# Half of the gate logits computed among the filter steps and kept in DRAM, filter taps in bf16 thirds, and modulation in another order, in an eight-core backbone kernel

## The chip, the cores and the metric

The kernel runs on the eight cores of one Trainium2 chip. All cores run the same program on their own 1280 tokens (ten tiles of 128); nothing is exchanged between them. The metric is the device time in microseconds of the slowest core.

## What is computed

One layer of a diffusion backbone. The weights are shared by all tokens; the modulation comes from a condition vector.

```python
mod = silu(c) @ w_ada + b_ada                      # shift, scale, gate, twice
h = rmsnorm(x, g_pre_m) * (1.0 + scale_m) + shift_m
proj = h @ w_in                                    # hyena 3x1024, q k v g 4x1024, gate logits 2x2048
k = filter MLP(positions) -> taps (L, 2, 2, 1024) * exp(-t*|decay|), normalised, to frequencies
y_hy = x2 * fftconv(x1 * fftconv(v, k0), k1)       # order-2 long convolution
y_ret = groupnorm(retention(q, k, v)) * silu(g)    # 8 heads, both directions
merged = sigmoid(g_hy) * (y_hy @ w_br_hy) + sigmoid(g_ret) * (y_ret @ w_br_ret)
x = x + gate_m * rmsnorm(merged @ w_out, g_post_m)
x = x + gate_f * rmsnorm(ConvFFN(rmsnorm(x) * (1 + scale_f) + shift_f), g_post_f)
```

The filters depend on positions and filter weights alone, not on x.

## The kernel before

Everything stays on a core. Weights come from DRAM as fp32 and are cast to bf16 by the transfer into a ring of 1 MB slots. All these transfers are issued on the pool (GpSimd) queue in one planned order (wplan): pump issues the next entry as soon as its slot's last user has released it (w_rel) and its phase is open. x tiles, constants and scratch go over the sp queue. A helper class records every operation with the buffers it reads and writes and places the waits; each engine runs its instructions in the order of the program. weave interleaves several generators into one program order, a few operations at a time in proportion to given counts. PSUM has eight banks; a matmul that starts a new sum in a bank waits until all readers of the old contents are done.

The stages, in order:

1. Filter stage. mlp makes the hidden layer h2T of the filter in fp32. Then for eight channel blocks cb, f1(cb) makes the taps and f2(cb) turns them into frequencies. f1 has ten rounds tt: hmm(tt+1) is the tap's fp32 matmul (L814) into bank 6 or 7, env (L829) the decay on ScalarE, then on VectorE the product H (L839) and the sum s_bf (L843), on ScalarE the absolute value (L842), on GpSimd the difference d_bf (L844), and nrm (L823) adds up the norm of the round before. f2 has five rounds: products of 128x256 (L870, L875) into banks 3 and 4, a copy Cs on ScalarE (L878), four Kst operations on VectorE (L882); its result goes to DRAM (kscr). f1_end (L854, L855) opens each step and writes the norm to nscr. f2(cb) and f1(cb+1) are woven; f1(0) stands alone in the first stretch. Step 0 to 7 below means cb.

2. side(...) is woven in as well. It holds the first eight modulation blocks (mod_acc, L756: sixteen matmuls over two wada tiles; mod_fin: a copy of the row on ScalarE, L761, four small fp32 matmuls, L763, an addition on VectorE), the ten x tiles (x_front: square and scale; x_trans and x_evac: transposes into hT) and the modulation of hT by token group (modulate, L802, on VectorE and GpSimd in turn). plan_ says which step holds which: first stretch block 0 and tiles 0, 1; step 0 block 1, tiles 2, 3; step 1 blocks 2, 3, tile 4; step 2 block 4, tile 5; step 3 blocks 5, 6, tile 6; step 4 block 7, tile 7; step 5 tile 8, group 0; step 6 tile 9, group 1; step 7 group 2 and the retention tables.

3. Retention, eight heads. ret_A(h) does q, k, v, g of ten tiles (L1037, two wqkvg tiles of weights per head, banks 0 and 1 in turn) and one modulation block between tiles 5 and 6, in the same banks. It is woven with ret_B(h-1): states(n) puts the products of k and v into bank 4 or 7 (L1092, L1094) and VectorE runs the chain over them (L1106); scores, out, norm and to_yret (L1191, bank 7) follow. The ring has five slots here: the order is two wqkvg, two wada, and so on.

4. Hyena, eight blocks: hy_A (L1299) makes the projections and a modulation block, hy_B the two convolutions.

5. Merge (L1482, L1490): for n of 16, for three token groups, 2 x 16 matmuls of gate logits from hT, a sigmoid on ScalarE, 2 x 8 matmuls of the branches, two products and a sum on VectorE.

6. Output projection (L1528), up-projection with convolution (L1601), down-projection (L1681).

## Time and profile before

| | us |
|---|---|
| median of three runs | 3158.73 |
| lowest, highest | 3158.67, 3186.83 |
| span of the profiled execution (slowest core) | 3156.0 |
| TensorE busy in it | 2764.7 (88%) |
| VectorE, ScalarE, GpSimd busy | 1420.3, 985.5, 205.0 |

The profiled execution is a single run. Its time is the span of the slowest core; its busy times are sums over all stages, so what a change in one stage is worth has to be read from that stage's stretch. The granted clock is the share of TensorE's 2.4 GHz that the chip gave: 0.50 is 1.2 GHz throughout, 1.00 is 2.4 GHz, and what lies between is a stretch that had both.

### The profile page before, as it was taken

To read this page: it belongs to the slowest core of one execution; us is meant where nothing else is said; L and a number is where in the kernel's file an instruction comes from. 1 tells how busy PE (TensorE), PEld (TensorE's weight loads), DVE (VectorE), ACT (ScalarE), POOL (GpSimd) and SP (SyncE) were. 2 spreads that over 40 slices of the span, in tenths; PEclk is the share of its full clock that TensorE was granted. 3 is DMA by queue.
4 is the path that set the end of the run, shared out by engine and by line. 5 is a ranking of instruction groups with operands and counts; after the bars stand their busy time and mean duration, and the time that the engine had idled before them with its cause. 6 is when DMAs were issued, how large, how long until landed. Compare 5 with 4: busy or idle time off the path is not lost.

```text
span 3156.0 us, 42133 instructions; the slowest of 8 cores (3115.1 to 3156.0 us)
## 1 busy us (share of the span) xinstructions
PE 2764.7 (88%) x14667; PEld 1456.5 (46%) x14904; DVE 1420.3 (45%) x3006; ACT 985.5 (31%) x1989; POOL 205.0 (6%) x320
## 2 busy tenths in 40 slices
PE   6777767888877878679999998899999999999988
PEld 2444333434444444445555544455555555544434
DVE  5445534546566666642222145555555555500112
ACT  3444334455532222211111133344444444300101
POOL 2222300000000000000000000000000000000000
PEclk9777678989988899889999999899999999999999
DMA  9664025454464335233333563233333332477978
GB/s 197 123 140 114 19 64 105 87 105 87 99 130 88 64 82 104 54 61 60 61 61 67 100 181 120 54 56 66 61 61 66 56 67 54 79 148 127 182 155 217
DMA packets 58637, 301.49 MB, mean 96 GB/s; under 512 B 5995, under 2 KB 17803, under 8 KB 27836
## 3 DMA queue, kind: packets, MB, share of 16 engines
q0 software_dynamic: 31536, 208.88, 37.1%
q1 hardware_dynamic: 26892, 89.91, 8.3%
q8 instruction: 121, 1.98, 0.2%
q14 instruction: 88, 0.72, 0.1%
HBM read 470.88 MB, written 36.75 MB: 161 GB/s over the span
## 4 chain that ended last, share of the span: by engine, by line
PE 77%; DVE 9%; DMA 6%; issue 4%; ACT 3%; DVEq 0%; POOL 0%; ACTq 0%; SPq 0%; POOLq 0%
PE pb L1601 24%; PE pb L1681 10%; PE pb L1482 9%; PE pb L1037 8%; PE pb L1299 6%; PE pb L1490 4%; PE pb L875 3%; PE pb L814 3%; PE pb L1388 2%; DMA ring<-wqkvg 2%; PE pb L1528 2%; DMA xg0x<-xmd 2%; DVE Kst L882 1%; PE pb L1420 1%; PE pb L763 1%
## 5 line engine op out<-in xcount | busy, mean ns | idle before, releaser
L1601 PE MATMUL pb<-h,ring 128*128 128x512 bf16 (+1 forms) x4141 | 762.1, 344 | 19.1 <-DVE h L802 8.9
L1601 PEld LDWEIGHTS pb<-h,ring 128*128 128x128 bf16 x4224 | 414.9, 98 | 365.4 <-issue 17.5
L1037 PE MATMUL pb<-ring,hT 128*128 128x512 bf16 x1242 | 307.3, 401 | 33.0 <-DMA ring<-wqkvg 20.8
L1482 PE MATMUL pb<-hT,ring 128*128 128x512 bf16 (+1 forms) x1504 | 282.9, 345 | 1.7
L1299 PE MATMUL pb<-hT,ring 128*128 128x512 bf16 (+1 forms) x1128 | 233.4, 363 | 1.8 <-issue 0.5
L1681 PE MATMUL pb<-ring,actB 128*128 128x512 bf16 x979 | 221.3, 379 | 2.4 <-DMA ring<-wdn 1.4
L1037 PEld LDWEIGHTS pb<-ring,hT 128*128 128x128 bf16 x1280 | 127.2, 102 | 185.8 <-issue 63.2
L1482 PEld LDWEIGHTS pb<-hT,ring 128*128 128x128 bf16 x1536 | 150.8, 98 | 128.7 <-issue 3.4
L1299 PEld LDWEIGHTS pb<-hT,ring 128*128 128x128 bf16 x1152 | 117.4, 103 | 100.7 <-issue 25.8
L1528 PE MATMUL pb<-ring,merged 128*128 128x512 bf16 x625 | 143.8, 389 | 19.9 <-DVE h L795 12.1
L1610 ACT ACTIVATE uraw<-pb 128x512 f32<-128x512 f32 (+1 forms) x264 | 137.7, 521 | 68.1 <-DVE ob L1260 32.9
L1681 PE MATMUL pb<-ring,actA 128*128 128x512 bf16 x627 | 141.4, 384 | 15.0 <-DVE f L1690 10.3
L1681 PEld LDWEIGHTS pb<-ring,actB 128*128 128x128 bf16 x1000 | 97.8, 98 | 120.0 <-issue 2.3
L1690 DVE TENSOR_TENSOR f<-pb,gf0x 128x512 f32<-128x512 f32 x32 | 21.9, 690 | 278.4 <-PE pb L1681 246.5
L1260 DVE SCALAR_TENSOR_TENSOR ob<-uraw,cpack,ob 128x2 f32<-128x2 f32 (+1 forms) x176 | 146.7, 876 | 0.0
L1609 ACT ACTIVATE ob<-pb,cpack 128x512 f32<-128x512 f32 x132 | 81.5, 617 | 200.1 <-PE pb L1601 197.7
L1688 ACT ACTIVATE f<-pb 128x512 f32<-128x512 f32 x40 | 23.9, 596 | 314.9 <-PE pb L1681 294.9
L1260 DVE SCALAR_TENSOR_TENSOR ob<-uraw,fcwA,ob 128x6 f32<-128x6 f32 x88 | 20.2, 230 | 205.9 <-ACT uraw L1610 205.9
L882 DVE TENSOR_TENSOR Kst<-pb,Cs 128x256 bf16<-128x256 f32 x160 | 56.7, 416 | 119.8 <-ACT Cs L878 116.4
L1528 PEld LDWEIGHTS pb<-ring,merged 128*128 128x128 bf16 x640 | 62.9, 100 | 95.2 <-issue 26.8
L1681 PEld LDWEIGHTS pb<-ring,actA 128*128 128x128 bf16 x640 | 63.2, 99 | 91.8 <-issue 18.6
L1373 PE MATMUL pb<-identb,ab 128*128 128x128 bf16 x128 | 15.9, 264 | 96.4 <-DVE ab L1369 90.6
(366 smaller groups left out, 3638.0 us busy)
## 6 DMA issues: line engine op xcount, KB each, us to landing
ring<-wada POOLq DMA_DIRECT2D x48, 1024.0 KB, 14.4
ring<-wup POOLq DMA_DIRECT2D x44, 1024.0 KB, 8.9
ring<-wdn POOLq DMA_DIRECT2D x40, 1024.0 KB, 9.7
ring<-wqkvg POOLq DMA_DIRECT2D x16, 1024.0 KB, 11.5
ring<-wmg POOLq DMA_DIRECT2D x16, 1024.0 KB, 8.2
kscr<-Kst SPq DMA_DIRECT2D x8, 1280.0 KB
ring<-whyA POOLq DMA_DIRECT2D x8, 1024.0 KB, 8.4
ring<-wmb POOLq DMA_DIRECT2D x16, 512.0 KB, 8.9
```

The lines of the kernel that those rows point to most:

```text
L814: S.op("pe", lambda e: e.matmul(pbank[bank][:, :], h2T[:, tt * 128:(tt + 1) * 128], w3s[i_][:], start=True, stop=True), r=h2T.b + w3s[i_]. ...
L875: S.op("pe", lambda e: e.matmul(pbank[3 + par][:, hf * 256:(hf + 1) * 256], m_[:, tt, f0:f0 + 128], x_[:, t0 + tt, :], start=(k == 0 and p ...
L882: S.op("dve", lambda e: e.tensor_tensor(Kst[:, :, ri, gt, fp * 128:(fp + 1) * 128], v3(pbank[3][:, :])[:, ri], v3(Cs[:])[:, ri], ALU.subtr ...
L1037: S.op("pe", lambda e: e.matmul(pbank[bank][:, :], hT[:, kc, ti * 128:(ti + 1) * 128], wv[:, kc % 8, :], start=(kc == 0), stop=(kc == 15)) ...
L1260: S.op("dve", lambda e: e.scalar_tensor_tensor(out, in0, sc, in1, ALU.mult, ALU.add), r=r_ + raw_.b + [CB], w=w_)
L1299: S.op("pe", lambda e: e.matmul(pbank[bank][:, 0:n_], wv[:, kc, c0w:c0w + 128], hT[:, kc, c0:c0 + n_], start=(kc == 0), stop=(kc == 15)), ...
L1482: S.op("pe", lambda e: e.matmul(pbank[b0 + i_][:, 0:n_], wg[:, kc, i_ * 128:(i_ + 1) * 128], hT[:, kc, c0:c0 + n_], start=(kc == 0), stop= ...
L1490: S.op("pe", lambda e: e.matmul(pbank[b0 + 2 + i_][:, 0:n_], wbx[:, cc, :], ysrc[:, cc, c0:c0 + n_], start=(cc == 0), stop=(cc == 7)), r=w ...
L1528: S.op("pe", lambda e: e.matmul(pbank[bank][:, :], mergedT[:, kc, ti * 128:(ti + 1) * 128], wv[:, k, :], start=(kc == 0), stop=(kc == 15)) ...
L1601: S.op("pe", lambda e: e.matmul(ps, wv[:, kc, p * 128:(p + 1) * 128], h2[:, kc, c0:c0 + n_], start=(kc == 0), stop=(kc == 15)), r=wb + [h2 ...
L1610: S.op("act", lambda e: e.activation(raw[:, c0:c0 + n_], ps, AF.Copy), r=pB, w=[raw.b[g]])
L1681: S.op("pe", lambda e: e.matmul(pbank[bank][:, :], tl[:, aj, ti * 128:(ti + 1) * 128], wv[:, jj, :], start=(j == 0), stop=(j == NJ - 1)), ...
```

## The change

Four things.

The filter's hidden layer and its last weights are no longer multiplied in fp32. Each is split into three bf16 parts (a third is what is left after the first two). The hidden layer is split once, in mlp; the weights (now 128 x 1024 in a single buffer) once per step by w3split, woven into f1. hmm becomes four bf16 matmuls: three that hold six products of the parts, and one for the bias.

side is taken apart into mods, tiles, logits and mod_h, and the order is another: first stretch blocks 0, 1 and tiles 0 to 2; step 0 blocks 2 to 4 and tiles 3 to 5; step 1 blocks 5 to 7 and tiles 6 to 9; step 2 all of modulate, and with its groups 1 and 2 eight units of logits; steps 3 to 7 eight units each. A unit is sixteen matmuls of gate logits for one n below NG = 8, one branch and one token group, in bank 0 or 1, a copy on ScalarE into one of three buffers and a write to DRAM (gscr) on the sp queue. The merge takes these n from gscr (lt, three tiles of 128 x 1280, loaded on the sp queue) and applies the sigmoid to the tile; n_order mixes n with and without matmuls. lt stands in ring slots 6 and 7 meanwhile.

The ring's plan has lanes: A the main order, B the retention's modulation in slot 4 alone, O two wout tiles, U the FFN. In retention wqkvg has slots 0 to 3.

mod_fin loses its first copy, now mod_row, which stands right behind mod_acc. In retention the first half of mod_acc comes after tile 3, the second after tile 8, both in bank 7.

```diff
+    plan("A", "0", [0, 1, 2, 3], [("wada", i, 4096) for i in range(16)])
+    plan("A", "0", [0, 1, 2, 3], [("wmg", n, 4096) for n in range(NG)])
+    plan("A", "0", [0, 1, 2, 3], [("wqkvg", i, 4096) for i in range(16)])
+    plan("B", "R", [4], [("wada", i, 4096) for i in range(16, 32)])
...
+    n_order = [NG, 0, NG + 1, 1, NG + 2, 2, NG + 3, 3, NG + 4, 4, NG + 5, 5, 6, 7, NG + 6, NG + 7]
...
+        for c, (c0, n_) in enumerate(CG):
+            cs = slice(c0, c0 + n_)
+            S.op("act", lambda e: e.activation(hac[:, cs], hF[:, cs], AF.Copy), r=[hF.b[c]], w=[hac.b[c]])
+            S.op("dve", lambda e: e.tensor_copy(hab[0:64, cs], hac[0:64, cs]), r=[hac.b[c]], w=[hab.b[c]])
+            S.op("dve", lambda e: e.tensor_tensor(hF[64:128, cs], hF[64:128, cs], hac[64:128, cs], ALU.subtract), r=[hac.b[c]], w=[hF.b[c]])
+            S.op("act", lambda e: e.activation(hab[64:128, cs], hF[64:128, cs], AF.Copy), r=[hF.b[c]], w=[hab.b[c]])
+            S.op("dve", lambda e: e.tensor_tensor(hF[64:128, cs], hF[64:128, cs], hab[64:128, cs], ALU.subtract), r=[hab.b[c]], w=[hF.b[c]])
+            S.op("act", lambda e: e.activation(hac[64:128, cs], hF[64:128, cs], AF.Copy), r=[hF.b[c]], w=[hac.b[c]])
+            yield
...
+        S.op("act", lambda e: e.activation(x0[:], w3s[:], AF.Copy), r=w3s.b, w=x0.b)
+        S.op("pool", lambda e: e.tensor_tensor(w3s[:], w3s[:], x0[:], ALU.subtract), r=x0.b, w=w3s.b)
+        yield
+        S.op("act", lambda e: e.activation(x1[:], w3s[:], AF.Copy), r=w3s.b, w=x1.b)
+        S.op("pool", lambda e: e.tensor_tensor(w3s[:], w3s[:], x1[:], ALU.subtract), r=x1.b, w=w3s.b)
+        yield
+        S.op("act", lambda e: e.activation(x2[:], w3s[:], AF.Copy), r=w3s.b, w=x2.b)
+        yield
+        S.op("dve", lambda e: e.tensor_copy(x0[64:128, 512:1024], x1[64:128, 512:1024]), r=x1.b, w=x0.b)
+        S.op("dve", lambda e: e.tensor_copy(x0[96:128, 512:1024], x2[96:128, 512:1024]), r=x2.b, w=x0.b)
+        S.op("dve", lambda e: e.tensor_copy(x2[64:128, 0:512], x0[64:128, 0:512]), r=x0.b, w=x2.b)
...
+    def mod_row(bank, mr):
+        S.op("act", lambda e: e.activation(mr[:], pbank[bank][:, :], AF.Copy), r=PB(bank), w=mr.b)
+
     def mod_fin(cblk, bank, mr):
-        S.op("act", lambda e: e.activation(mr[:], pbank[bank][:, :], AF.Copy), r=PB(bank), w=mr.b)
...
-            S.op("pe", lambda e: e.matmul(pbank[bank][:, :], h2T[:, tt * 128:(tt + 1) * 128], w3s[i_][:], start=True, stop=True),
-                 r=h2T.b + w3s[i_].b, w=PB(bank))
+            S.op("pe", lambda e: e.matmul(pbank[bank][:, :], hab[:, ts], x0[:, 0:512], start=True, stop=False), r=hb + x0.b, w=PB(bank), sig=False)
+            S.op("pe", lambda e: e.matmul(pbank[bank][:, :], hab[:, ts], x1[:, 0:512], start=False, stop=False), r=x1.b, w=PB(bank), sig=False)
+            S.op("pe", lambda e: e.matmul(pbank[bank][:, :], hac[:, ts], x2[:, 0:512], start=False, stop=False), r=x2.b, w=PB(bank), sig=False)
+            S.op("pe", lambda e: e.matmul(pbank[bank][:, :], ones3[:], x0[:, 512:1024], start=False, stop=True), r=ones3.b, w=PB(bank))
...
+        order = [(n, i, g) for g in range(3) for n in range(2) for i in range(2)]
+        order += [(n, i, g) for n in range(2, NG) for i in range(2) for g in range(3)]
...
+            for kc in range(16):
+                S.op("pe", lambda e: e.matmul(pbank[bank][:, 0:n_], wv[:, kc, i * 128:(i + 1) * 128], hT[:, kc, c0:c0 + n_],
+                                              start=(kc == 0), stop=(kc == 15)), r=wb + [hT.b[g]], w=PB(bank), sig=(kc == 15))
...
+            S.op("act", lambda e: e.activation(st[:, 0:n_], pbank[bank][:, 0:n_], AF.Copy), r=PB(bank), w=st.b)
+            S.dma("sp", gscr[n, i][:, c0:c0 + n_], st[:, 0:n_], r=st.b, w=[GSCR[n][i][g]])
...
             for k in range(4):
                 modulate(hT, g, 0, MODB[0:8], range(4 * k, 4 * k + 4))
+                if g >= 1:
+                    next(LG)
                 yield
...
-    weave((f1(0), 11), (side((0,), (0, 1), ()), 9))
+    w3load(1)
+    weave((f1(0), 11), (mods((0, 1)), 6), (tiles((0, 1, 2)), 9))
...
+        jobs = [(f2(cb), 6)]
+        if cb == 0:
+            jobs += [(mods((2, 3, 4)), 9), (tiles((3, 4, 5)), 9)]
+        elif cb == 1:
+            jobs += [(mods((5, 6, 7)), 9), (tiles((6, 7, 8, 9)), 12)]
+        elif cb == 2:
+            jobs.append((mod_h(), 12))
+        else:
+            jobs.append((some(LG, 8), 8))
...
             if ti == 5:
                 trans(h, 0)
-                mb = pbk()
-                mod_acc(8 + h, mb)
-                yield
-                mod_fin(8 + h, mb, mrowL)
+            if ti == 3:
+                mod_acc(8 + h, 7, (0,))
             if ti == 8:
                 trans(h, 1)
+                mod_acc(8 + h, 7, (1,))
+                mod_row(7, mrowL)
+                yield
+                mod_fin(8 + h, 7, mrowL)
...
+    def lt_load():
+        k = lt_n["loaded"]
+        if k < len(lt_order):
+            n, i = lt_order[k]
+            S.dma("sp", lt[k % 3][:], gscr[n, i], r=GSCR[n][i], w=lt[k % 3].b)
+            lt_n["loaded"] += 1
...
+                S.op("act", lambda e: e.activation(t_[:], t_[:], AF.Sigmoid), r=t_.b, w=t_.b)
...
+                if n < NG:
+                    continue
```

## Rows read from the trace of the kernel before

**Rows 1.** Spans and granted clock of the cores: the slowest core

```profile
core 6: 3156.0 us, clock 0.927
```

**Rows 2.** Stretch; PE, PEld, DVE, ACT, POOL busy; PEclk, DMA, GB/s: retention, merge

```profile
424.00:878.00 454.00, 379.96 (x2240) 190.08 (x2278) 229.19 (x716) 214.23 (x583) 18.62 (x35) 0.91 0.46 92
1378.60:1796.30 417.70, 416.02 (x2273) 226.04 (x2306) 85.59 (x142) 52.05 (x98) 16.38 (x31) 0.99 0.35 67
```

**Rows 3.** Same columns: first stretch, then filter steps 0 to 7

```profile
0.00:68.41 68.41, 40.54 (x116) 15.62 (x116) 35.25 (x78) 26.99 (x45) 15.73 (x25) 1.00 0.97 194
68.41:117.57 49.16, 35.48 (x174) 20.64 (x171) 24.25 (x50) 22.59 (x36) 10.60 (x12) 0.82 0.57 136
117.57:166.00 48.43, 35.86 (x178) 20.13 (x177) 22.56 (x49) 19.83 (x32) 11.43 (x14) 0.75 0.78 148
166.00:209.98 43.98, 32.32 (x158) 17.92 (x154) 22.04 (x48) 19.05 (x31) 10.83 (x12) 0.77 0.53 113
209.98:257.48 47.50, 35.21 (x180) 20.26 (x179) 22.21 (x50) 19.82 (x32) 11.67 (x14) 0.79 0.74 150
257.48:302.36 44.88, 32.62 (x147) 18.20 (x147) 22.45 (x50) 20.51 (x32) 10.85 (x12) 0.77 0.52 112
302.36:350.18 47.82, 34.28 (x130) 18.79 (x130) 25.91 (x55) 19.04 (x31) 15.43 (x18) 0.64 0.14 49
350.18:397.99 47.81, 33.31 (x128) 18.08 (x127) 25.91 (x55) 17.20 (x30) 15.40 (x18) 0.64 0.09 28
397.99:426.70 28.71, 17.96 (x80) 10.95 (x82) 16.54 (x53) 12.00 (x33) 0.60 (x1) 0.62 0.11 42
```

**Rows 4.** Timeline, TensorE, step 5: start, us, instruction, idle before, releaser

```profile
311.95 2.04 PE L814 MATMUL pb<-w3s0x,h2T 65*128 65x512 f32 x2 [2.04 <-DVE hts1x L839]
...
325.69 1.02 PE L814 MATMUL pb<-w3s0x,h2T 65*128 65x512 f32 x2
```

**Rows 5.** Timeline, ScalarE: an operation of 512 columns, first stretch

```profile
28.48 0.63 ACT L717 ACTIVATE h2T<-arg1x 64x512 f32<-64x512 f32 x1 [2.96 <-DVE arg1x L715]
```

**Rows 6.** Timeline, GpSimd: d_bf without and with VectorE's sum beside it

```profile
42.34 0.73 POOL L844 TENSOR_TENSOR d_bf0x<-hts0x 128x256 bf16<-128x256 f32 x1
...
46.17 0.97 POOL L844 TENSOR_TENSOR d_bf0x<-hts1x 128x256 bf16<-128x256 f32 x1 [3.09 <-DVE hts1x L839]
```

**Rows 7.** Line L763, mod_fin: TensorE's idle time before it, us, times

```profile
  ACT mrowL L761: 17.5, 9
  ACT mrow L761: 15.9, 7
```

**Rows 8.** Timeline, TensorE: two head boundaries of the retention

```profile
477.88 1.90 PE L1037 MATMUL pb<-ring,hT 128*128 128x512 bf16 x8
...
491.74 0.52 PE L1019 MATMUL pb<-identb,QKt 128*128 128x128 bf16 x3
...
589.51 3.62 PE L1037 MATMUL pb<-ring,hT 128*128 128x512 bf16 x8
...
598.12 0.43 PE L1019 MATMUL pb<-identb,QKt 128*128 128x128 bf16 x4
```

**Rows 9.** Timeline, TensorE and VectorE: states(3) and its chain

```profile
610.08 3.62 PE L1037 MATMUL pb<-ring,hT 128*128 128x512 bf16 x16
...
613.43 0.60 DVE L1106 SCALAR_TENSOR_TENSOR RA2x<-XS0x,cdcol,pb 128x128 f32<-128x128 f32 x2
```

**Rows 10.** Timeline, TensorE and ScalarE: mod_fin, tiles 7, 8, what follows

```profile
621.15 1.02 PE L763 MATMUL pb<-cpack,mrowL 128*128 128x2 f32 x8 [0.80 <-ACT mrowL L761]
...
625.71 7.07 PE L1037 MATMUL pb<-ring,hT 128*128 128x512 bf16 x31
...
632.85 0.28 ACT L1058 ACTIVATE Gn<-pb 128x128 f32<-128x128 f32 x1
...
634.50 0.40 ACT L1187 ACTIVATE yr<-y13x,rsd 128x128 bf16<-128x128 f32 x1
...
637.63 1.00 ACT L1023 ACTIVATE QKT<-pb 128x1024 bf16<-128x1024 bf16 x1
```

More of the change, by code:

```diff
@@ L568, in w_take, with w_rel @@
     def w_take(name, idx):
-        i = wst["taken"]
-        assert wplan[i][0] == name and wplan[i][1] == idx, (wplan[i], name, idx)
+        eid = queued[(name, idx)].pop(0)
         pump()
-        assert wst["issued"] > i, ("not issued", wplan[i], wslot[i], wphase[i])
-        wst["taken"] += 1
-        tl = slot_tiles[wslot[i]]
-        return tl, tl.b, i
-    def w_rel(i):
-        released.add(i)
+        assert lanes[eid[0]]["issued"] > eid[1], ("not issued", name, idx)
+        tl = slot_tiles[lanes[eid[0]]["ents"][eid[1]][1]]
+        return tl, tl.b, eid
+    def w_rel(eid):
+        released.add(eid)
         pump()
@@ L846, in f1 @@
                 nrm(tt - 1)
+            if tt >= 3 and tt % 2:
+                next(split, None)
             yield
         nrm(NT - 1)
+        for _ in split:
+            pass
+        w3load(cb + 2)
         yield
@@ L896, in drive, with pbk, mods @@
                     a = next(ga, "end") != "end"
-    def side(mods, tiles, groups):
-        for c in mods:
+    rot = {"p": 0}
+    def pbk():
+        rot["p"] ^= 1
+        return rot["p"]
+    def mods(cs):
+        for c in cs:
             mod_acc(c, 2, (0,))
@@ L910, in side, with tiles @@
             yield
-        for ti in tiles:
+    def tiles(tis):
+        for ti in tis:
             x_front(ti, xin[ti % 2][:], xin[ti % 2].b, xn[ti % 2], ssx, True)
@@ L967, in build @@
         weave(*jobs)
+    for _ in LG:
+        pass
     nrows = q2([32, 128], F32, "nrows")
@@ L1314, in hy_A @@
                 mod_acc(16 + cb, mb)
+                mod_row(mb, mrowL)
                 yield
@@ L1496, in build @@
             par ^= 1
-        w_rel(wi)
+        if n >= NG:
+            w_rel(wi)
+        else:
+            lt_load()
+            lt_load()
         w_rel(wi2)
+        if lt_n["used"] == len(lt_order) and "O" not in opened:
+            mem.free(*lt)
+            w_open("O")
     p5.free()
```

211 lines of the change are left out of this document (128 added, 83 removed).

## The prediction

> **What bounds the kernel now.** I read the cores first: the profiled core took 3156.0 us [rows 1], and the median of the runs shown is 3158.7, so 2.7 us lie around the span. All sums below are made against 3156.0 and 2.7 is put back at the end. Then the busy times by stage. In the merge (gate logits L1482, branches L1490) TensorE is busy 416.0 of 417.7 us at a granted clock of 0.99, which is 2.4 GHz: nothing but fewer matmuls shortens it [rows 2]. The filter stage, in its nine parts, is the opposite: no engine reaches 0.8 of a step, TensorE has 32 to 36 us of 44 to 49, and its granted clock is 0.62 to 0.82, a mix of 2.4 and 1.2 GHz [rows 3]. The instructions say why: one tap (hmm, L814) takes 1.02 us as a pair or 2.04 us, by the clock, and TensorE stands 2.04 us waiting for VectorE's multiply of the tap before [rows 4]. It is a loop of latencies, and each item put into it costs time.
>
> What an item costs follows from the steps [rows 3]. Steps 2 and 4 hold one modulation and one x tile each: 44.0 and 44.9, mean 44.4. Steps 1 and 3 hold one modulation more: 48.4 and 47.5, so a modulation is M = 3.5. Step 0 has one x tile more than steps 2 and 4: T = 4.7. A bare step is then B = 44.4 - 3.5 - 4.7 = 36.2. Steps 5 and 6 hold one tile and the modulation of one token group, G = 47.8 - 36.2 - 4.7 = 6.9.
>
> **The merge: what is removed.** 768 of the 2304 matmuls go (eight n, two branches, three groups, sixteen each). 417.7 / 2304 = 0.181 us each, so 139.2 us. New are loads of stored logits. They are issued two n ahead except for n = 6 and 7, which follow n = 5 directly and wait for a tile freed only at its end; TensorE has two groups of 16 matmuls (7 us) of cover there. I put 5 us for both, between 0 and 12 (12 if each load and its sigmoid take 13 us). Sigmoids, the sp queue's loads and the pool queue lie under TensorE. Merge: -134.
>
> **Filter taps.** Two fp32 instructions (1.02 us fast, 2.04 slow) become four bf16 ones of 512 columns; at the merge's pace, weighted by columns (0.181 x 6/5 = 0.217), 0.87 fast, twice that slow. That is 0.15 us of 1.02, so the taps' new type saves 12 us of TensorE in 80 taps and next to nothing of the loop. It costs the splitting. At the start, six dependent operations for each of three chunks, ScalarE and VectorE in turn, at 0.63 us [rows 5] plus handover: 18 x 0.63 is 11 us, the last chunk is half: +10, all of it ahead of the first tap. In each step three ScalarE copies of 1024 columns (about 1.1 us each by the same row), two GpSimd subtractions and three small VectorE copies: I add 1.5 us to B (between 0 and 5), B' = 37.7.
>
> GpSimd's subtraction d_bf of 256 columns takes 0.73 us, and 0.97 where VectorE's s_bf runs beside it [rows 6]. The new ones, four times as wide, are about 2.9 us. The Trainium skill (SBUF — State Buffer, "Who interferes with whom") says that VectorE, with two SBUF inputs, and GpSimd take one port pair in turns and for a whole instruction. The stretched 0.97 agrees. By that rule each subtraction holds up VectorE's sums by up to 2.9 us, two a step, which in first stretch and steps 0 to 2 would make the forecast some 20 us later; by the stretch seen, 0.24 us each time, nothing.
>
> **Modulation first.** The modulations and tiles move ahead: two and three in the first stretch, three and three in step 0, three and four in step 1. Splitting off mod_row puts the row's copy right behind the matmuls. TensorE waited 15.9 us for seven of these copies [rows 7], 2.3 each; I take half as gained, M' = 2.3. First stretch: 68.4 + 10 + (2 x 2.3 + 3 x 4.7) - (3.5 + 9.4) = 84.2, that is +15.8. Step 0: 37.7 + 6.9 + 14.1 = 58.7, +9.5. Step 1: 37.7 + 6.9 + 18.8 = 63.4, +15.0. Transfers: the first stretch kept the DMA engines 0.97 busy at 194 GB/s [rows 3]. By the end of step 1 some 32 MB must have landed (16 weight tiles and 10 x tiles of 1 MB, the rest tables): 165 us at that rate, and step 1 ends at 206. Hidden, but not by much in step 0.
>
> **The logits in the later steps.** 48 units of 16 matmuls. All twelve calls of modulate now lie in step 2, eight of them with a unit of 512 columns (3.5 us). Four iterations without: 4 x 36.2 / 11 + 6.9 = 20. Eight with: TensorE's own sum, 3.5 unit, 0.9 tap, 0.2 norm, half of a 1.9 filter product, 5.5 each: 44. Step 2: 64.5, +20.5. In steps 3 to 6 a unit stands in TensorE's queue just where it used to wait for VectorE, so I make TensorE the bound: 73 products of 256 columns at 0.109 are 8.0, units 139.2 x 40/48 less the short ones, on average 22.3, taps 8.6, norms 2.2: 41.1 us at 2.4 GHz, and 1.5 for handovers: 42.6. Before they took 188.0 together, so -17.6. Step 7: 8.0 + 23.2 + 2 = 33, +4.5. Queued behind a unit on ScalarE is its copy to SBUF and then the envelope of the next tap; the tap itself comes later still. The units' transfers, 8 MB of weights and 10.5 MB of stored logits, are 95 us of DMA at 194 GB/s in some 268 us, where the engines are 0.09 to 0.74 busy now [rows 3]; the writes go on the sp queue ahead of kscr, with nothing waiting there.
>
> Filter stage in all: 15.8 + 9.5 + 15.0 + 20.5 - 17.6 + 4.5 = +48. Bounds: +20 if items overlap each other in steps 0 to 2; +116 if a unit adds its 22.3 to B' in steps 3 to 6 (60 a step).
>
> **Retention.** Weights of q, k, v, g get four slots of their own, the modulation one. Before, the second half of a head's weights was asked for when the head before ended: head 1 needed 477.88 to 491.7 for a tile that takes 3.6, later heads like 589.5 to 598.1 [rows 8]. The gain is 10.4 once and, the first half staying at 1.2 GHz after the idle time ahead of it, 3.6 for six heads: -32. But the modulation now adds up in bank 7, and its first half is emitted right behind states(3), which uses bank 7 too. TensorE is through with states(3) and goes on with the next tile at 610.1; VectorE reads that bank until 614.0 [rows 9]. TensorE would now stand 4.0 us there in seven heads: +28, and the q, k, v, g tile is queued behind. Second, the closing half, its copy and mod_fin now follow one another after tile 8 with no matmuls between. ScalarE runs behind there: tile 7's matmuls end at about 629.2 (half of the row of 31), its last copy at 633.1, the norm's at 634.9 [rows 10]. With the transposes' copy (1.0) and the row's (0.6 by [rows 5]) behind that, the row is there some 7.3 us after the tile, and TensorE, with 1.2 us of transposes and modulation of its own, waits 6 for it, against 0.8 now [rows 10]; a later wait gives back about 1: 4.3 in seven heads, +30. Retention: -32 + 28 + 30 = +26, between -10 (both covered) and +45 (slow clock after each stall). In the Hyena steps mod_row may save half of the rest of the 17.5 us [rows 7]: -5.
>
> **Sum.** 3156 - 134 + 48 + 26 - 5 = 3091, with 2.7 around it 3093.7: I predict 3093 us.
>
> **Rivals.** (a) Everything overlaps: steps 0 to 2 near their engines' sums (+20), retention's waits replace others (-10). 3158.7 - 137 + 20 - 10 = 3032 or so. For it: no engine is full in steps 0 to 2. Against: T and M were paid in full in the steps of before. Chance 0.2. (b) The units add to the loop instead of filling its idle time: 17 us in each of steps 3 to 6 and 13 in step 7, 3093 + 81 = 3174, slower by 0.5%, same. Against it: the taps stay one iteration ahead of VectorE. Chance 0.1. (c) On the other side: the granted clock stays as low in steps 2 to 7 as it is now. TensorE's work there is 241 us at 2.4 GHz (logits 139, five steps of taps and norms 54, six of products 48). The forecast's gain of 65 us is gone when it takes 306, a mean clock of 0.79; at 1.2 GHz throughout it takes 482, and the kernel 3320. For it: those steps show 0.62 to 0.79 now [rows 3]. Against: TensorE is then busy nearly without a gap, and retention, at 380 of 454 us, has 0.91 [rows 2]. Chance of 3190 and above 0.06. (d) The own slot does what its name says and bank 7 costs nothing: retention -32, 3035. Chance 0.1, beside (a). (e) The new type changes no time: that is the forecast already; if the lock on the port pair holds in full, 3113, within the forecast's range, chance 0.1 of it. The forecast, 3062 to 3125, has 0.54.
>
> **How the numbers follow.** The likeliest is 3093. To leave out no more than 2 in 10 the range reaches into (a) and (d) below and into (b) above: 3040 to 3150. A measurement here can tell about 1% (32 us) from no change. Faster than 3127: most of the forecast, (a) and (d), 0.80. Within 1%: the forecast's upper end and (b), 0.13. Slower: (c) and (b) with retention's +45, 0.07.
>
> **What would show it.** Merge: about 283 us at a clock of 0.99 or more. Filter stage: 475 us, with steps 3 to 6 at 42 to 44 us, a granted clock over 0.9 and TensorE over 0.9 busy; steps 0, 1 and 2 near 59, 63 and 64. Retention: no wait for wqkvg, but L756 behind VectorE's chain L1106 by 4 us, and L763 behind mrowL by some 6. It would be wrong if the steps with logits show a clock under 0.8, or if TensorE waits for VectorE's taps in them as now, or if a transfer (weights in step 0, stored logits at n = 6 and 7) ends waits for more than 10 us.

## The result, and the profile after

The changed kernel is faster by 0.7%: the ratio of its times to those of the kernel before is 0.9934, with a 95% interval of 0.9906 to 0.9962 (medians of 20 runs each 3158.24 and 3174.48 us; they contain runs in which one die was disturbed, which the ratio leaves out). That is 21 us of 3158.7, within the 1% that counts as no change here. I had forecast 3093, a gain of 65 us, and a chance of 0.13 for what came. The profiled execution has core 7 as its slowest, 3137.9 us against 3156.0 [rows 1], 18.1 less.

```profile
core 7: 3137.9 us, clock 0.935
```

The filter stage, first stretch and steps 0 to 7, answers to [rows 3], retention and merge to [rows 2]. Columns: stretch; its length, PE, PEld, DVE, ACT, POOL busy (instructions); PEclk, DMA share, GB/s.

```profile
0.00:84.24 84.24, 37.42 (x176) 15.93 (x176) 48.34 (x99) 41.42 (x67) 25.12 (x31) 0.91 0.99 200
84.24:129.62 45.38, 36.12 (x259) 21.14 (x256) 28.97 (x57) 31.00 (x49) 16.59 (x18) 0.84 1.00 213
129.62:197.58 67.96, 38.65 (x269) 23.05 (x267) 29.01 (x61) 30.53 (x49) 16.64 (x18) 0.76 0.95 192
197.58:256.28 58.70, 50.10 (x270) 27.78 (x271) 36.30 (x82) 22.84 (x37) 25.65 (x28) 0.91 0.24 78
256.28:295.93 39.65, 37.98 (x253) 24.32 (x251) 20.10 (x46) 20.82 (x36) 14.55 (x14) 1.00 0.65 141
295.93:339.40 43.47, 41.71 (x264) 25.56 (x263) 21.20 (x48) 21.80 (x36) 14.52 (x14) 1.00 0.49 117
339.40:389.70 50.30, 44.34 (x265) 26.29 (x264) 21.29 (x48) 21.69 (x36) 13.97 (x13) 0.97 0.50 125
389.70:434.83 45.13, 43.68 (x267) 25.70 (x265) 20.78 (x46) 18.61 (x33) 10.00 (x11) 1.00 0.37 104
434.83:472.45 37.62, 31.43 (x197) 19.90 (x196) 13.70 (x43) 16.50 (x45) 1.62 (x3) 0.91 0.48 117
...
470.60:948.20 477.60, 372.00 (x2098) 183.60 (x2097) 207.00 (x647) 199.89 (x547) 16.34 (x31) 0.87 0.44 84
1481.30:1768.60 287.30, 281.81 (x1537) 151.34 (x1537) 84.69 (x142) 45.68 (x66) 13.20 (x25) 0.98 0.48 104
```

Two things are to be seen. Steps 3 to 6 are what the prediction drew: TensorE busy in 38 to 44 of 40 to 50 us, at a granted clock of 0.97 to 1.00 where it had 0.64 to 0.79 [rows 3]. And the retention, from its first tile to its last, takes 477.6 us where the kernel before took 420.6 (424.0 to 844.6, also counted from the first to the last tile of q, k, v, g). Core 6 is near the upper end of its kernel: over the eight cores the retention takes 402 to 422 us before (median 411.9) and 474 to 478 in the changed kernel (475.8).

By stages, from the first instruction of one to the first of the next (the retention to its last tile), in us (core 6 before, core 7 after):

| | before | after | difference | forecast |
|---|---|---|---|---|
| filter stage | 424.0 | 470.6 | +46.6 | +48 |
| retention | 420.6 | 477.6 | +57.0 | +26 |
| Hyena and what lies up to the merge | 534.0 | 533.1 | -0.9 | -5 |
| merge | 417.7 | 287.3 | -130.4 | -134 |
| output, up, down projection | 1359.7 | 1369.3 | +9.6 | 0 |
| sum | 3156.0 | 3137.9 | -18.1 | -65 |

Merge and filter stage came within 4 us of the forecast; the gain was lost in the retention. What TensorE waits for there, over the retention and a little beyond it (waiting instruction, releaser, us in total, times, longest):

```profile
PE pb L803 <- ACT mrowL L799: 43.6, 8, 6.2
PE pb L794 <- DVE RA2x L1208: 27.7, 7, 4.1
PE pb L1293 <- ACT yret L1296: 23.0, 7, 3.3
PE pb L1137 <- ACT Gn L1158: 14.6, 1, 14.6
```

L794 is mod_acc, L803 mod_fin, L1293 to_yret, L1137 the q, k, v, g tile. Both waits that the prediction named are there, the first at its price (3.96 us a head, 4.0 forecast), the second at 5.9 against a forecast of 6. The wait for wqkvg, 20.8 us in seven places in the kernel before, is gone. How one such head looks on TensorE's timeline (start, us, instruction, idle before it and its releaser):

```profile
548.85 1.04 PE L794 MATMUL pb<-ring,sT 128*32 128x512 bf16 x8 [3.94 <-DVE RA2x L1208]
549.82 5.75 PE L1137 MATMUL pb<-ring,hT 128*128 128x512 bf16 x16
...
555.74 3.62 PE L1137 MATMUL pb<-ring,hT 128*128 128x512 bf16 x16
...
572.10 0.62 PE L794 MATMUL pb<-ring,sT 128*32 128x512 bf16 x8
...
578.87 1.84 PE L803 MATMUL pb<-cpack,mrowL 128*128 128x2 f32 x8 [6.15 <-ACT mrowL L799]
580.57 5.72 PE L1137 MATMUL pb<-ring,hT 128*128 128x512 bf16 x16
...
590.01 0.27 PE L1293 MATMUL pb<-identb,yr 128*128 128x128 bf16 x2 [3.27 <-ACT yret L1296]
```

A tile is sixteen matmuls and takes 3.62 us at 2.4 GHz. The tile behind a new stall takes 5.7 here and 4.5 to 6.2 in the other heads, because its first matmuls run at 1.2 GHz: of the tile at 549.82, ten matmuls start 0.43 us apart and the last four 0.22. The granted clock of that stretch (columns as above):

```profile
549.80:554.10 4.30, 4.30 (x15) 1.53 (x12) 0.00 (x0) 0.00 (x0) 0.53 (x1) 0.50 0.67 99
```

The small ones beside it take about twice as long too: half a modulation 1.04 instead of 0.62, mod_fin 1.84 instead of 1.02. The prediction's sum charged a stall with its waiting time and left this out.

### The profile page after: what moved, and what is told of

Same layout as the page of the kernel before. It is cut to its first block, busy times and chain, and to the rows that moved or that the text cites. A ratio compares the mean times of both kernels' runs of the same rounds, so it can differ in the third digit from the quotient of the medians.

```text
span 3137.9 us, 42941 instructions; the slowest of 8 cores (3099.6 to 3137.9 us)
## 1 busy us (share of the span) xinstructions
PE 2725.1 (87%) x15064; PEld 1438.0 (46%) x15064; DVE 1440.6 (46%) x3042; ACT 1027.4 (33%) x2038; POOL 236.8 (8%) x336
## 4 chain that ended last, share of the span: by engine, by line
PE 76%; DVE 9%; DMA 6%; ACT 4%; issue 4%; DVEq 0%; ACTq 0%; SPq 0%; POOL 0%; POOLq 0%
PE pb L1735 24%; PE pb L1815 10%; PE pb L1137 10%; PE pb L1401 6%; PE pb L1608 5%; PE pb L1617 4%; PE pb L995 4%; PE pb L1491 2%; DMA kscr<-Kst 2%; PE pb L1662 2%; DMA xg0x<-xmd 2%; PE pb L927 2%; PE pb L1523 1%; PE pb L1521 1%; PE pb L803 1%
## 5 line engine op out<-in xcount | busy, mean ns | idle before, releaser
L1735 PE MATMUL pb<-h,ring 128*128 128x512 bf16 (+1 forms) x4224 | 766.5, 345 | 14.6 <-DVE h L842 8.9
L1137 PE MATMUL pb<-ring,hT 128*128 128x512 bf16 x1280 | 320.8, 409 | 14.6 <-ACT Gn L1158 14.6
L1401 PE MATMUL pb<-hT,ring 128*128 128x512 bf16 (+1 forms) x1152 | 239.3, 364 | 4.5 <-DVE modT L805 4.5
L1137 PEld LDWEIGHTS pb<-ring,hT 128*128 128x128 bf16 x1280 | 130.7, 105 | 178.8 <-issue 63.6
L1401 PEld LDWEIGHTS pb<-hT,ring 128*128 128x128 bf16 x1152 | 117.2, 103 | 106.0 <-issue 31.4
L1608 PE MATMUL pb<-hT,ring 128*128 128x512 bf16 (+1 forms) x768 | 146.0, 349 | 0.0
L995 PE MATMUL pb<-hT,ring 128*128 128x512 bf16 (+1 forms) x768 | 145.9, 344 | 0.0
L1608 PEld LDWEIGHTS pb<-hT,ring 128*128 128x128 bf16 x768 | 76.0, 99 | 66.4 <-issue 5.2
```

The costliest lines, as they stand in the source:

```text
L995: S.op("pe", lambda e: e.matmul(pbank[bank][:, 0:n_], wv[:, kc, i * 128:(i + 1) * 128], hT[:, kc, c0:c0 + n_], start=(kc == 0), stop=(kc = ...
L1137: S.op("pe", lambda e: e.matmul(pbank[bank][:, :], hT[:, kc, ti * 128:(ti + 1) * 128], wv[:, kc % 8, :], start=(kc == 0), stop=(kc == 15)) ...
L1401: S.op("pe", lambda e: e.matmul(pbank[bank][:, 0:n_], wv[:, kc, c0w:c0w + 128], hT[:, kc, c0:c0 + n_], start=(kc == 0), stop=(kc == 15)), ...
L1608: S.op("pe", lambda e: e.matmul(pbank[b0 + i_][:, 0:n_], wg[:, kc, i_ * 128:(i_ + 1) * 128], hT[:, kc, c0:c0 + n_], start=(kc == 0), stop= ...
L1735: S.op("pe", lambda e: e.matmul(ps, wv[:, kc, p * 128:(p + 1) * 128], h2[:, kc, c0:c0 + n_], start=(kc == 0), stop=(kc == 15)), r=wb + [h2 ...
```

## The experiments

The theory after the result, called S in the expectations: the retention's loss is the two new stalls, each with its wait and with the 1.2 GHz behind it, and nothing else in the retention is near its limit. Its rivals: only the waits count (W); the retention is held by VectorE or ScalarE and a stall taken away comes back elsewhere (P). For the other stages: the logits add to the loop, the bf16 thirds gain or cost something of their own, the first steps are bound by transfers. Times are ratios to the kernel before, which ran beside each. "Against the changed kernel" is the difference of the ratios from 0.9934, times 3158.7; the changed kernel's own interval, 9 us to either side, comes on top of each run's. The head's period is the mean distance of the first half of the modulation over heads 1 to 7; waits and the excess of slow tiles over 3.62 us are per head. Retention, period, waits and slow tiles are those of the slowest core; the period's median over the eight cores stands beside it.

| run | ratio, 95% interval | us against the changed kernel | retention, us | period | median period | waits | slow tiles |
|---|---|---|---|---|---|---|---|
| before | 1 | | 420.6 | 52.4 | 51.1 | 7.0 | 3.4 |
| changed kernel | 0.9934 (0.9906 to 0.9962) | 0 | 477.6 | 60.7 | 60.6 | 13.2 | 4.5 |
| a1_half0 | 0.9846 (0.9822 to 0.9870) | -28 | 446.4 | 56.8 | 54.5 | 9.2 | 5.4 |
| a2_fin | 0.9839 (0.9749 to 0.9929) | -30 | 432.0 | 55.1 | 55.1 | 9.0 | 3.7 |
| a3_both | 0.9683 (0.9643 to 0.9722) | -79 | 393.2 | 49.5 | 49.5 | 5.2 | 2.1 |
| a4_fill | 0.9919 (0.9877 to 0.9961) | -5 | 458.7 | 57.8 | 58.3 | 8.3 | 2.5 |
| a5_fill2 | 0.9878 (0.9827 to 0.9929) | -18 | 452.3 | 57.1 | 57.6 | 4.3 | 2.1 |
| b3_late | 0.9505 (0.9478 to 0.9533) | -135 | 348.3 | 43.7 | 43.7 | 1.5 | 0.1 |

### The first stall: a tile between the two users of bank 7

```diff
-            if ti == 3:
+            if ti == 4:
                 mod_acc(8 + h, 7, (0,))
```

> The changed kernel with one line altered: in retention the first half of a modulation block is emitted after tile 4 in place of tile 3, so that a whole tile of matmuls (3.6 us) stands between states(3) and it, both of which use bank 7. Theory S (the wait, and the 1.2 GHz that follows it, both belong to the stall): the wait of 3.94 us behind VectorE's chain goes, and the modulation's half (1.04 us there, 0.61 elsewhere) and the next tile (5.75, 3.62 elsewhere) go back to full speed: 6.5 us in seven heads, retention 477.6 -> about 432, time about 45 us below the changed kernel. Theory W (only the wait counts, the slow clock comes anyway): 3.9 x 7 = 28 us. Theory P (retention is held by VectorE or ScalarE, the wait only moves on): the head's period stays at 60.7 us and the time within 10 us of the changed kernel.

The wait behind VectorE's chain is gone. On core 6, the slowest, the head's period falls by 3.9 us, which is the wait alone, and the time by 28 us, as W had it. But W's reason does not hold. In this core's timeline the half takes 0.61 and the tile behind it 3.63, as S said; in exchange the tile behind to_yret's wait, which took 3.61 us in head 1 of the changed kernel, is now a slow one. TensorE's timeline of core 6:

```profile
717.71 0.61 PE L794 MATMUL pb<-ring,sT 128*32 128x512 bf16 x8
718.26 3.63 PE L1137 MATMUL pb<-ring,hT 128*128 128x512 bf16 x16
...
753.08 0.37 PE L1293 MATMUL pb<-identb,yr 128*128 128x128 bf16 x2 [3.27 <-ACT yret L1296]
753.25 6.34 PE L1137 MATMUL pb<-ring,hT 128*128 128x512 bf16 x16
```

Cores 3 and 5 are like core 6. On the other five the tile behind to_yret's wait is a fast one in every head, the period is 54.4 to 54.6 us and the retention 432 to 436, which is what S forecast (about 432). TensorE's timeline of core 1, at the same place:

```profile
582.72 0.27 PE L1293 MATMUL pb<-identb,yr 128*128 128x128 bf16 x2 [3.27 <-ACT yret L1296]
582.85 3.61 PE L1137 MATMUL pb<-ring,hT 128*128 128x512 bf16 x16
```

All eight run the same program, in the same execution, with the same wait. So the stall carried its 6 us a head, as S says, and on three cores another slow tile came in its place: whether a wait of 3.27 us has a slow tile behind it is not settled by the program alone.

### The second stall: a tile between the row's copy and mod_fin

```diff
+            if ti == 7:
+                mod_acc(8 + h, 7, (1,))
+                mod_row(7, mrowL)
             if ti == 8:
                 trans(h, 1)
-                mod_acc(8 + h, 7, (1,))
-                mod_row(7, mrowL)
-                yield
                 mod_fin(8 + h, 7, mrowL)
+                yield
```

> The changed kernel with the second half of the modulation block and its row's copy emitted after tile 7 in place of tile 8, mod_fin after tile 8 as before: one tile of matmuls stands between the row's copy and mod_fin. Theory S: the wait for the row (5.85 us in seven heads) falls under 1, and mod_fin (1.84, 1.02 elsewhere) and the tile behind it (5.72) go back to full speed: 8 us a head, less 2 to 3 if the tile behind the later stall at to_yret (3.27) now runs at 1.2 GHz in its place: 37 to 56 us below the changed kernel. Theory W: 5.05 x 7 = 35 us. Theory P: within 10 us of the changed kernel.

The wait for the row is gone. The retention is 45.6 us shorter, the period 5.6 us: between W and S, within S's range (37 to 56) by the trace. The measured time says 30, with an interval of 28 us to either side, which tells it from neither. Part of the gain went to the next thing that is late: to_yret now waits 2.96 us for ScalarE's yr and 2.04 for its copy (5.0 a head) where it waited 3.28.

### Both

> Both moves at once. Theory S: the head's period of 60.7 us falls to between 46 and 49 (below the 52.4 of the kernel before, which waited for weights at the head's boundary), retention to about 370 to 395, and the time to 82 to 101 us below the changed kernel, that is 3 to 4% below the kernel before. Theory W: 63 us below the changed kernel. Theory P: within 15 us of it.

The period falls to 49.5 (46 to 49 expected), 2.8 below that of the kernel before (1.6 by the medians of the cores), and the time by 79 us, to 3.2% under it. P is out. S's range was missed by 3 us in the time, which is less than its interval; by the spans of the slowest cores the gain is 75.9 (3137.9 to 3062.0). By the times both together give more than the sum of each alone, 79 against 58, but within the intervals; by the retention's median over the cores it is 84 against 40 and 47, so the two add up. TensorE's timeline over one head:

```profile
744.54 0.61 PE L794 MATMUL pb<-ring,sT 128*32 128x512 bf16 x8
745.09 3.63 PE L1137 MATMUL pb<-ring,hT 128*128 128x512 bf16 x16
...
762.02 1.01 PE L803 MATMUL pb<-cpack,mrowL 128*128 128x2 f32 x8
...
769.53 0.61 PE L1294 MATMUL pb<-identb,yr 128*128 128x128 bf16 x8 [3.04 <-ACT yr L1290]
772.36 0.37 PE L1294 MATMUL pb<-identb,yr 128*128 128x128 bf16 x2 [2.22 <-ACT yret L1297]
772.53 6.19 PE L1137 MATMUL pb<-ring,hT 128*128 128x512 bf16 x16
```

No wait is left at L794 and L803 here; the one slow tile of the head stands behind to_yret's two waits.

### The stalls filled with work that nobody reads

```diff
                 mod_row(7, mrowL)
+                for q in range(22):
+                    S.op("pe", lambda e: e.matmul(pbank[4][:, :], ident_b[:], wvs[0][:, q % 8, :], start=True, stop=True),
+                         r=wl[0][1] + [CB], w=PB(4), sig=(q == 21))
                 yield
                 mod_fin(8 + h, 7, mrowL)
```

> The changed kernel with 22 matmuls of 512 columns added in every head between the row's copy and mod_fin, into bank 4, which nobody uses there; their result is read by nobody. Both stalls stay where they are; the second is filled with work that does nothing, 4.8 us at 2.4 GHz. Theory S (the low clock comes from TensorE standing still): the wait before mod_fin falls from 5.85 to 1 or 2, mod_fin and the tile behind it run at full speed, and the kernel is faster by some 2.9 us a head, 20 us in all, although TensorE has more to do. Rival: the slow matmuls behind mod_fin have another cause (their data, ScalarE's copies): the period stays at 60.7 us, or grows by what of the added work overhangs.

The second run fills the first stall as well, with 18 matmuls into bank 2 ahead of mod_acc's first half.

> The changed kernel with both stalls of the retention filled with matmuls that nobody reads: 22 of 512 columns ahead of mod_fin (bank 4) as in the run that filled that one alone, and 18 ahead of the modulation's first half (bank 2), in seven heads. All waits on other engines stay as they are. Theory S (TensorE's low clock follows its standing still): the wait of 3.96 us behind VectorE's chain falls under 0.5, the slow tiles of 512 columns (4.47 us a head in the changed kernel, 2.54 with one stall filled) fall to about 0.5, and the head's period, 60.7 in the changed kernel and 57.8 with one stall filled, to about 55.5: some 30 us below the changed kernel although TensorE has 8.7 us a head more to do. Rival (the slow tiles belong to the places, or to the power that more work takes): period at 57.8 or above.

TensorE does 4.8 and 8.7 us a head more, and the heads become shorter: 60.7, 57.8, 57.1 on the slowest cores, 60.6, 58.3, 57.6 in the median of the eight. With one stall filled the slow tiles fall from 4.5 to 2.5 a head and mod_fin from 1.84 to 1.02, 18.9 us over the retention, as S said. Filling the first as well gave under a third of what I expected, 57.1 and not 55.5: to_yret's wait is left, and the tile behind it is slow in 46 of 48 heads over the cores. TensorE's timeline with both filled (L1173 is the filling, L1300 to_yret):

```profile
743.54 4.92 PE L1173 MATMUL pb<-ring,identb 128*128 128x512 bf16 x22
749.75 1.02 PE L803 MATMUL pb<-cpack,mrowL 128*128 128x2 f32 x8 [1.29 <-ACT mrowL L799]
750.64 3.61 PE L1137 MATMUL pb<-ring,hT 128*128 128x512 bf16 x16
...
757.97 0.37 PE L1300 MATMUL pb<-identb,yr 128*128 128x128 bf16 x2 [3.27 <-ACT yret L1303]
758.13 6.40 PE L1137 MATMUL pb<-ring,hT 128*128 128x512 bf16 x16
```

The times (-5 and -18 us) have intervals of 13 and 16 us to either side; the verdict on the low clock rests on the timelines and on the periods. It is settled by them: the tile behind mod_fin, at the same place and with the same weights and data, takes 5.72 us behind idle time and 3.61 behind matmuls of no use. Over the eight cores it is slow in all 48 heads of the changed kernel and in 8 of 48 with the second stall filled. The Trainium skill (TensorE: Matmul & The Clock Gate, "HAM oscillation — how this bites in real kernels") describes the same pattern, an engine that stands waiting before each group of matmuls and so begins each group at the low clock, paying every time. The traces here agree for the waits of 3.9 and 5.8 us, which have a slow tile behind them in every head of the changed kernel, with one limit: to_yret's 3.3 us have one in 13 of its 48.

### Without any stall in the retention

Both moves, and to_yret of head h behind states(0) of head h+1 (its last two tiles in bank 5), and t1, t2 in another stretch of SBUF.

```diff
         states(0)
+        if h > 0:
+            to_yret(range(8), 0, h - 1)
+            to_yret(range(8, 10), 1024, h - 1)
         yield
...
-        to_yret(range(8), 0)
+        if h == 7:
+            to_yret(range(8), 0)
         yield
-        to_yret(range(8, 10), 1024)
+        if h == 7:
+            to_yret(range(8, 10), 1024)
```

> Both moves of the modulation (first half after tile 4, second half and row after tile 7), and two more places where TensorE stands in the retention: (1) to_yret of head h is emitted one head later, behind states(0) of head h+1, its last two tiles in bank 5 in place of 7, so that ScalarE's yr and yret copies are long done (the kernel with both moves alone still waits 2.96 + 2.19 us a head there and has 2.1 us of slow tiles); (2) t1 and t2 are placed in another stretch of SBUF, so that the first tile of head 0 doesn't wait for the write of Kst to DRAM. Theory S (the stalls carry the loss): the head's period falls from 49.5 to 42 to 44 us, the matmuls' own time at 2.4 GHz, and the wait of 14.6 us ahead of head 0's third tile falls under 4: retention about 335 to 350 us against 477.6 of the changed kernel and 420.6 of the kernel before, the time 3.5 to 4.5% under the changed kernel. Rival (VectorE or ScalarE set the head's period): it stays over 48 us and the next wait is one for t10x or QKt.

The time is 4.95% under the kernel before and 135 us under the changed one. In the retention TensorE is busy in 332 of 348 us at a granted clock of 1.00. The stretch from the first to the last tile, columns as above:

```profile
471.90:819.80 347.90, 332.28 (x2094) 168.62 (x2093) 206.06 (x644) 195.38 (x540) 16.34 (x31) 1.00 0.62 115
```

And the longest of TensorE's waits that are left there, in us in all:

```profile
PE pb L1195 <- ACT yret L1298: 6.5, 7, 1.0
PE pb L794 <- DMA ring<-wada: 5.1, 1, 5.1
```

The 14.6 us ahead of head 0's third tile are 0.3. VectorE and ScalarE are busy 206 and 195 us of 348: they were not the bound. This is the version to keep, with the taps of the next section.

### The parts of the filter stage

**Taps in fp32 again**, hidden layer and weights unsplit, one fp32 matmul a tap, w3split gone, w3b as before:

```diff
-            S.op("pe", lambda e: e.matmul(pbank[bank][:, :], hab[:, ts], x0[:, 0:512], start=True, stop=False), r=hb + x0.b, w=PB(bank), sig=False)
...
-            S.op("pe", lambda e: e.matmul(pbank[bank][:, :], ones3[:], x0[:, 512:1024], start=False, stop=True), r=ones3.b, w=PB(bank))
+            S.op("pe", lambda e: e.matmul(pbank[bank][:, :], h2T[:, tt * 128:(tt + 1) * 128], w3s[i_][:], start=True, stop=True),
+                 r=h2T.b + w3s[i_].b, w=PB(bank))
```

> The changed kernel with the filter taps in fp32 again (hidden layer and weights unsplit, one fp32 matmul a tap, w3split gone), all else as changed. By the prediction's terms: first stretch 10 us shorter, steps 0 to 2 about 1.5 each, steps 3 to 6 each 1.5 longer where TensorE is the bound (ten taps of 1.02 us in place of 0.87): between 10 us faster and 5 us slower in all. Rival A (the lock on the port pair holds: GpSimd's wide subtractions hold VectorE up): 20 to 30 us faster. Rival B (the new type is worth much of what the filter steps gained): 20 us slower or more.

Ratio 0.9863 (0.9834 to 0.9892): by the time the thirds cost 22 us, with 9 to either side and the changed kernel's 9 on top; by the length of the filter stage on the slowest cores it is 14 (470.6 and 457.0), and the rest lies in stages that have no taps. The time is rival A's; the place is not. Of this kernel the first stretch and steps 0 to 2:

```profile
0.00:72.20 72.20, 46.26 (x157) 19.13 (x157) 38.06 (x86) 31.21 (x52) 16.94 (x27) 1.00 0.98 199
72.20:122.60 50.40, 38.59 (x238) 22.37 (x234) 25.99 (x55) 28.34 (x44) 13.33 (x16) 0.82 1.01 207
122.60:180.40 57.80, 44.00 (x248) 25.77 (x245) 28.16 (x58) 28.20 (x48) 12.66 (x16) 0.71 1.01 203
180.40:243.00 62.60, 53.70 (x257) 28.41 (x256) 34.90 (x79) 20.27 (x35) 21.49 (x26) 0.87 0.29 81
```

The first stretch is 12 us shorter (the split ahead of the first tap, forecast at 10) and step 1 10 shorter; steps 0 and 2 are 5 and 4 longer, and steps 3 to 6 are equal (178.3 against 178.6 together). If the port pair held VectorE up in each step, step 0, which TensorE does not bound, would be shorter too; VectorE's sums themselves are shown further down.

**Half of the modulation's weights not transferred**, from the fifth tile on, with every instruction of the engines kept:

```diff
+                if name == "wada" and 4 <= idx < 16:
+                    n = n // 2
                 S.dma("pool", tl[:, 0:n], din[name][idx][:, 0:n], w=tl.b)
```

> The changed kernel with only half of each of the modulation's weight tiles 4 to 15 transferred in the filter stage (the other half keeps what the slot held, so that the first eight modulation blocks are wrong from it): 6 MB less of 40 that the DMA engines move until the end of step 1, about 30 us at their 200 GB/s; every instruction of the engines stays. Theory D (first stretch to step 1 are bound by the transfers, and the 19.0 us that VectorE waits in step 1 for the write of Kst to DRAM is that queue): the three together fall from 197.6 to between 168 and 180, the wait of 19.0 mostly goes. Rival I (the items' work on the engines sets the time, as in the prediction's T and M): they stay within 6 us of 197.6 and the wait moves to another instruction.

Theory D holds for step 1 alone, 68.0 to 50.6. Step 0 (45.5) stays, although its DMA engines were busy to 1.00 in the changed kernel and are to 0.73 here: busy transfers are not yet a wait. The first stretch stays too (84.3), but of it the run says little: 16.4 MB were still moved in it, of 16.8. In step 1 the transfers were a wait, for VectorE and then for TensorE behind it. VectorE's longest wait in step 1 of the changed kernel, then TensorE's timeline there:

```profile
DVE Kst L934 <- DMA kscr<-Kst: 19.0, 1, 19.0
```

```profile
157.77 0.59 PE L858 MATMUL pb<-w3x00x,hab 128*128 128x512 bf16 x1 [18.09 <-DVE hts0x L886]
```

Steps 0 and 1 with half of the tiles' bytes, where that wait of VectorE is not found:

```profile
84.30:129.80 45.50, 34.79 (x254) 21.07 (x256) 28.98 (x57) 31.03 (x49) 16.60 (x18) 0.84 0.73 160
129.80:180.40 50.60, 36.64 (x264) 22.67 (x267) 29.03 (x61) 30.48 (x49) 16.65 (x18) 0.85 0.93 189
```

Step 0's Kst leaves for DRAM at 126.2 among the weights, and step 1 may not write Kst until it has left. Ratio 0.9871 (0.9842 to 0.9900), 20 us under the changed kernel; the filter stage is 16.7 us shorter.

**No early logits**, all sixteen n in the merge, all else as changed:

```diff
-NG = 8
+NG = 0
...
-                if g >= 1:
-                    next(LG)
...
-        else:
-            jobs.append((some(LG, 8), 8))
```

> The changed kernel without the early logits: no units in steps 2 to 7, all sixteen n multiplied in the merge, nothing written to or read from gscr; taps, order of the modulations, lanes and retention as changed. By the prediction: the merge goes back from 287 to 417 us, steps 3 to 6 back to B' = 37.7 or 36.2 each (179 -> about 148), step 7 to about 29, step 2 to about 58: +130 and about -40, 90 us slower than the changed kernel. Rival (b), the units add to the loop in full: the filter steps shorten by 100 us or more and the time is within 30 us of the changed kernel.

Ratio 1.0160 (1.0130 to 1.0189), 71 us slower than the changed kernel: moving the logits is worth 71 us, by far the best part of the change. Rival (b), the units added in full, is out. Steps 3 to 6 of this kernel:

```profile
253.30:287.20 33.90, 21.08 (x128) 12.97 (x129) 21.30 (x48) 17.84 (x28) 13.44 (x12) 0.92 0.16 62
287.20:322.10 34.90, 22.94 (x134) 13.64 (x133) 21.20 (x48) 17.73 (x28) 13.42 (x12) 0.89 0.20 64
322.10:356.50 34.40, 22.53 (x134) 13.32 (x133) 21.20 (x48) 17.84 (x28) 13.41 (x12) 0.90 0.15 50
356.50:390.20 33.70, 21.43 (x132) 12.79 (x129) 20.15 (x46) 15.23 (x25) 9.73 (x10) 0.91 0.09 35
```

A bare step is 34.2 us, not 36.2 or 37.7, so the eight units of a step cost (178.6 - 136.9) / 4 = 10.4 us each step, not the 4.9 that the forecast comes to (42.6 - 37.7); the merge gets 130 us longer without them. TensorE's 22 us of logits in a step are paid to half, because the loop leaves TensorE idle 12 to 13 of its 34 us. In this kernel the wait ahead of head 0's third tile is 9.0 us, against 14.6 in the changed one, where step 7's Kst is issued to DRAM right behind the logits' last writes, at 472.0, and takes 16.6 us to land.

**The two gains together**, the retention without stalls and the taps in fp32:

> The kernel with the moved modulation, the later to_yret and the other place for t1 and t2 (ratio 0.9505 to the kernel before), and the filter taps in fp32 again besides (17 to 22 us alone). Theory: the two lie in different stages and add up: filter stage about 454 in place of 470, retention 345 as without the fp32 taps, ratio 0.943 to 0.947. Rival: the filter's gain is given back at retention's start, ratio 0.950.

Ratio 0.9470 (0.9426 to 0.9514), 5.3% under the kernel before; filter stage 456.7, retention 343.7 on the slowest core, against 471.5 and 348.3 without the fp32 taps. By the stages they add up; by the time it is not shown, since the interval also holds the rival's 0.950.

## Why the prediction was wrong, point by point

**The merge** was right: -130.4 for -134, and so was the price of the loads at n = 6 and 7, put at 5 us. One of them costs TensorE 4.9: it waits for VectorE's tm, which waits 8.6 us for the sigmoid of lt, which waits for a load issued at 1702.7. ScalarE's timeline, then TensorE's:

```profile
1711.42 1.27 ACT L1598 ACTIVATE lt0x<-lt0x 128x1280 f32<-128x1280 f32 x1 [8.87 <-DMA lt0x<-gscr]
```

```profile
1713.70 1.86 PE L1617 MATMUL pb<-yret,ring 128*128 128x256 bf16 x8 [4.88 <-DVE tm1x L1619]
```

**The filter stage** was right in its sum, +46.6 for +48, and wrong in its parts. The first stretch came out exactly, 84.2. Step 0 took 45.4 for 58.7 and step 2 58.7 for 64.5: the items' prices M and T, read from steps with two or three items, don't add when three of each are woven (step 0 is shorter than the 49.2 us it took with half as many), nor do the units and modulate in step 2. That they overlap is rival (a)'s mechanism; what overlaps with what, no run here takes apart. Step 1 took 68.0 for 63.4, since "hidden, but not by much" failed: by its end 39.6 MB had been moved, not 32. I had left out the four wmg tiles, w3b at four times its size, and Kst's own writes. And steps 3 to 6 took 178.6 for 170.4, step 7 37.6 for 33. TensorE was the bound there at the clock forecast (0.97 to 1.00), so rival (c) is out with its own number (its 3320 should be 3334: 482 less 241 on top of 3093). Five errors of 5 to 13 us cancelled by luck; a sum that is right does not show that its terms are.

**The retention** was wrong, +57.0 for +26, and this is 31 of the 47 us by which the profiled execution missed 3091. By head:

| | forecast | measured |
|---|---|---|
| weights in their own slots: wait | -3.6 with the clock | -2.0 |
| ... slow tiles of the kernel before | (in it) | -3.4 |
| bank 7 | +4.0 | +4.0 |
| row's copy to mod_fin | +5.2 | +5.1 |
| to_yret's waits | -0.9 | -0.8 |
| slow tiles behind the stalls | none | +4.5 |
| slow mod_acc half and mod_fin | none | +1.3 |
| sum | +4.7 | +8.7 |

(The period grew by 8.3.) Both new waits were named, placed and priced within a microsecond. The step that failed is the terms +28 and +30 of the sum, 4.0 and 4.3 us in seven heads: each stall was charged with its waiting time alone. The clock behind them costs 5.8 us a head, where the slow tiles of the kernel before, now gone, cost 3.4. It was known and stood in the prediction three times: in the 3.6 us of gain at a head's boundary, of which 2.0 were waiting; as the doubled durations of [rows 4]; and as the upper bound, "+45 (slow clock after each stall)", which the measured +57 passes. It was taken into the range and not into the sum, though the same sentence that booked the gain should have booked the cost. Seven heads by 8.34 are 58.4, less 10.4 once at head 1 as forecast, and plus 5.7 that no step had: the wait ahead of head 0's third tile, 14.6 for 8.9, which the logits' writes lengthen. That is 53.7; some 3 us are left open.

Counterfactually the prediction was right about what the slots are for: with both stalls out of the way the period is 49.5 against 52.4 (51.1 by the median of the cores), and the wait for wqkvg at the boundaries is gone.

**Hyena**, forecast at -5: the wait of 9.7 us for a row's copy is gone, 4.5 for modT (L805) and 2.9 for a transfer (mG1x) are new, and the stage is as long as it was; the rest was not followed. (Rival (a)'s sum has 137 for merge and Hyena, which come to 139: 3030, not 3032.) **Around it all**, the last three stages took 9.6 us longer on the slowest core, though in them only the order and slots of the weights' transfers were changed (below).

**The thirds** were forecast as "next to nothing" and 10 us for the split, and cost 22, or 14 by the filter stage alone; the term of 10 in the first stretch was right, the 10 in step 1 are the transfers again. Weighed there was the lock on the port pair, at up to 20 us. The Trainium skill (SBUF — State Buffer, "Who interferes with whom") says that the one waits for the whole instruction of the other. The trace agrees where the two meet: VectorE's sum of 0.43 us becomes 2.17 beside GpSimd's subtraction of 2.13 (forecast 2.9). VectorE's timeline of the changed kernel, then GpSimd's:

```profile
106.18 2.17 DVE L890 TENSOR_TENSOR s_bf1x<-hts0x 128x256 bf16<-128x256 f32 x1
```

```profile
105.93 2.13 POOL L746 TENSOR_TENSOR w3s<-w3s,w3x00x 128x1024 f32<-128x1024 f32 x1 [0.70 <-ACT w3x00x L745]
```

But of the 80 sums two were stretched so (2.17 and 1.78), 3 us in all, about a seventh of the bound: the two must meet in time, and mostly they did not.

## What to carry to other kernels

A new stall of TensorE can cost a piece of the next tile at 1.2 GHz besides its wait, here 1 to 3 us with the small matmuls beside it on waits of 4 to 6; book it in the sum wherever the trace already shows slow matmuls behind idle time. Read a change on all cores before it is explained from the slowest: a1_half0 looked like the wait alone on three cores and like wait and clock on five. When a sum is given a PSUM bank that a neighbour reads, put a tile of other matmuls between them, and another between a copy and the matmul that reads it: two moved pieces, a later to_yret and another place for two tiles turned a loss of 57 us in the retention into a gain of 72. Before work is moved ahead, count all that the stretch must then transfer, writes too, and look for the buffer that can't be reused until its write has left.
